# Rows of the second norm from transposes of y, with x added per token

### What is the reference?

```python
h = rmsnorm(h_res, pre_mix_g[l])
q_da, k_da, v_da, q_g, k_g, v_g, g_g, lr_g = split_cols(h @ w_in[l])
...                                   # differential attention and gated linear attention
y = jnp.concatenate([o_da, o_gla], axis=-1) @ w_out[l]
h_res = h_res + rmsnorm(y, post_mix_g[l])          # x1
h = rmsnorm(h_res, pre_ffn_g[l])                   # second norm: needs the rms of x1 per token
y = conv_ffn(h, w_up[l], conv_w[l], conv_b[l], w_down[l])
h_res = h_res + rmsnorm(y, post_ffn_g[l])
return h_res[:, N_META:]
```

### What does the change do?

The transposes take y (`y_T`, before scaling by its norm) instead of x1. Four of the eight groups stand between the output and the up projection, in place of dummy matmuls (`busy`), the other four between the first up chunks. x is loaded a second time in natural layout (two DMAs of 1 MB on ScalarE's queue). ScalarE only copies each transposed group; VectorE then makes x1 in natural layout in four pieces of 128x1024 (`add_rows`, y times its per-token factor plus x), and ScalarE squares and sums these four pieces (`natural_square`). The queries' token groups are regrouped to meta and two blocks of 128, `up_lo(0)` is moved ahead of the third `scale_y`, and the load of the last gain row is moved behind `up_hi(1)`.

```diff
@@ ScalarE
+            def load_rows(t):
+                act_e.dma_start(x_nat[:, t, :], x_rows[t * P:(t + 1) * P, :]).then_inc(x_nat_landed, 16)
+
+            load_rows(0)
...
+            load_rows(1)
             out_half(N_OUT - 1, 0)
...
+            def natural(n):
+                act_e.wait_ge(nat_full, n + 1)
+                copy(x1_nat[:, n % 2, (n // 2) * BANK:(n // 2 + 1) * BANK], psum[:, NAT_BANKS[n], :]).then_inc(nat_free, 1)
+            def natural_square(t, h):
+                act_e.wait_ge(nat_added, 2 * h + t + 1)
+                act_e.activation(x_nat[:, t, h * CHUNK:(h + 1) * CHUNK], x1_nat[:, t, h * CHUNK:(h + 1) * CHUNK], ACT.Square,
+                                 accum_out=x1_ss[:, t, h:h + 1]).then_inc(nat_squared, 1)
+            natural(0)
             act_e.wait_ge(eps_made, 1)
             act_e.wait_ge(y_sums_full, 1)
...
             split_hi(act_e, OUT1 // RAW, 3)
-            act_e.dma_start(g_row, post_ffn_g[0:1, :].to_broadcast([P, d_model])).then_inc(g_row_landed, 16)
+            natural(1)
+            natural(2)
...
-            def natural(n):
-                act_e.wait_ge(nat_full, n + 1)
-                src = psum[:, nat_bank(n), :]
-                act_e.activation(nat_junk[:, n * BANK:(n + 1) * BANK], src, ACT.Square, accum_out=x1_ss[:, n % 2, n // 2:n // 2 + 1])\
-                    .then_inc(nat_squared, 1)
-                copy(x1_nat[:, n % 2, (n // 2) * BANK:(n // 2 + 1) * BANK], src).then_inc(nat_free, 1)
...
             up_hi(0)
+            natural(3)
             up_hi(1)
...
-            natural(3)
+            natural(7)
             up_hi(14)
             up_hi(15)
             split_ahead_up(0, 4)
-            natural(4)
             split_ahead_up(0, 5)
-            natural(5)
+            natural_square(0, 0)
+            natural_square(1, 0)
             split_ahead_up(0, 6)
-            natural(6)
-            natural(7)
+            natural_square(0, 1)
+            natural_square(1, 1)
             split_ahead_up(0, 7)
             split_ahead_up(1, 0)
@@ VectorE
             for g in range(1, KT // 2):
+                if g == 1:
+                    up_lo(0)
                 scale_y(2 * g, 2 * g + 2, g + 2)
-                up_lo(2 * g - 2)
+                if g > 1:
+                    up_lo(2 * g - 2)
                 add_x(2 * g, 2 * g + 2, g + 2)
...
+            def add_rows(t, h):
+                dve.wait_ge(nat_free, 4 * h + 4)
+                dve.wait_ge(x_nat_landed, 32)
+                x1 = x1_nat[:, t, h * CHUNK:(h + 1) * CHUNK]
+                dve.scalar_tensor_tensor(out=x1, in0=x1, scalar=y_rstd[:, t:t + 1],
+                                         in1=x_nat[:, t, h * CHUNK:(h + 1) * CHUNK], op0=ALU.mult, op1=ALU.add)\
+                    .then_inc(nat_added, 1)
             split_ahead_up(0, 4)
+            for t in range(2):
+                add_rows(t, 0)
             split_ahead_up(0, 6)
-            dve.wait_ge(nat_squared, 8)
+            for t in range(2):
+                add_rows(t, 1)
+            dve.wait_ge(nat_squared, 4)
             dve.tensor_reduce(x1_rstd[:, 0:2], x1_ss[:], AX.X, ALU.add).then_inc(x1_ms_ready, 1)
             split_ahead_up(1, 0)
@@ TensorE
+            for kk in range(4):
+                mm = product(2, RAW - 1, kk, 0, KT - 4 + kk, NQ)
+            mm.then_inc(y_half_made, 1)
+            for kk in range(4):
+                if kk == 3:
+                    pe.wait_ge(y_summed, 2 + KT // 2)
+                    token_sums(0, y_acc[:, 0, :])
+                mm = product(3, RAW - 1, kk, 1, KT - 4 + kk, NQ)
+            mm.then_inc(chunk_used, 1)
+            natural(0)
             pe.wait_ge(y_squared, KT)
             token_sums(1, y_sq[:, 1, :]).then_inc(y_sums_full, 1)
-            busy(Y2_BANK, 2)
+            natural(1)
             pe.wait_ge(y_rstd_made, 1)
...
             mm.then_inc(row_full, 1)
-            busy(NAT_BANK, 6)
+            natural(2)
+            pe.wait_ge(nat_free, 1)
+            natural(3)
...
-            natural(0)
             for j in range(2, RAW):
                 project_chunk(pe, OUT1 // RAW, j, 2 * (j % 2), 0, NQ,
                               None if j % 2 else lambda k: pe.wait_ge(a_ready, KT + k + 1), k0=4 * (j // 2))
-                natural(j - 1)
-            natural(7)
-            pe.wait_ge(nat_free, 7)
+                if j < 6:
+                    pe.wait_ge(nat_free, j + 2)
+                    natural(j + 2)
+            pe.wait_ge(nat_free, 8)
             pe.wait_ge(halo_summed, 1)
```

More of the change, by code:

```diff
@@ L105, in gla_base, with trunk @@
     return 60 + 8 * hd
-def trunk(nc, features, columns, lr_columns, w_in, da_lambda, gate_rows, w_out, w_up, w_down, post_ffn_g,
+def trunk(nc, features, x_rows, columns, lr_columns, w_in, da_lambda, gate_rows, w_out, w_up, w_down, post_ffn_g,
           out):
@@ L213, in trunk @@
         y_rstd = sb("y_rstd", [P, 3])
-        x1_ss = sb("x1_ss", [P, 2, 4])
+        x1_ss = sb("x1_ss", [P, 2, 2])
         x1_rstd = sb("x1_rstd", [P, 3])
@@ L308, in trunk @@
         y_acc = tile(2, 2).rearrange("p (m t) -> p m t", m=2)[:, :, 0:NQ]
-        nat_junk = tile(8, KT)[:, 0:8 * BANK]
+        x_nat = tile(8, KT)[:, 0:2 * d_model].rearrange("p (t f) -> p t f", t=2)
         act = proj[:, 0:NF * seq]
@@ L364, in trunk @@
         y_scaled, x1_ready = sem("y_scaled"), sem("x1_ready")
-        nat_full, nat_free, nat_squared = sem("nat_full"), sem("nat_free"), sem("nat_squared")
+        x_nat_landed = sem("x_nat_landed")
+        nat_full, nat_free, nat_added, nat_squared = (
+            sem(n) for n in ("nat_full", "nat_free", "nat_added", "nat_squared"))
         row_copied = sem("row_copied")
@@ L442, in free @@
             return side_free[turn(step, n) % SIDE]
-        GROUPS = ((0, P), (P, 2 * P), (NQ - P, NQ))
+        GROUPS = (NM, NM + P, 0)
         SUMS = 260
-        def nat_bank(n):
-            return ROW_BANK if n == 7 else NAT_BANK
+        NAT_BANKS = (NAT_BANK, 0, 1, NAT_BANK, NAT_BANK, NAT_BANK, NAT_BANK, NAT_BANK)
         def chain(eng, s):
@@ L840, in _ @@
             up_hi(0)
+            natural(3)
             up_hi(1)
+            act_e.dma_start(g_row, post_ffn_g[0:1, :].to_broadcast([P, d_model])).then_inc(g_row_landed, 16)
             for k in range(2, 6):
@@ L846, in _ @@
             up_hi(7)
-            natural(0)
+            natural(4)
             up_hi(8)
@@ L850, in _ @@
             split_ahead_up(0, 1)
-            natural(1)
+            natural(5)
             up_hi(10)
@@ L854, in _ @@
             split_ahead_up(0, 2)
-            natural(2)
+            natural(6)
             up_hi(12)
@@ L1431, in spread @@
                 rows = rstd.shape[0]
-                last = cols.stop - cols.start
-                return pe.matmul(psum[:, bank, cols], rstd.broadcast_to([rows, P]), ident[0:rows, rows - last:rows],
+                return pe.matmul(psum[:, bank, cols], rstd.broadcast_to([rows, P]), ident[0:rows, 0:cols.stop - cols.start],
                                  start=True, stop=True)
@@ L1684, in _ @@
             await_split(pe, OUT1 // RAW - 1, RAW - 1)
[L1685 to L1688, removed]
             for b in range(SIDE):
@@ L1693, in token_sums, with natural @@
             def token_sums(n, squares):
-                for c, (a, b) in enumerate(GROUPS):
-                    mm = pe.matmul(psum[:, ROW_BANK, SUMS + c:SUMS + c + 1], squares[:, a:b], ones[:, 0:1],
-                                   start=(n == 0 and c == 0), stop=(n == 1 and c == 2))
-                return mm
-            pe.wait_ge(y_summed, 2 + KT // 2)
-            token_sums(0, y_acc[:, 0, :])
+                for c in (2, 0, 1):
+                    rows = NM if n == 1 and c == 2 else P
+                    a = GROUPS[c]
+                    mm = pe.matmul(psum[0:rows, ROW_BANK, SUMS + c:SUMS + c + 1], squares[:, a:a + rows], ones[:, 0:1],
+                                   start=(n == 0 and c == 2), stop=(n == 1 and c == 1))
+                return mm
+            def natural(n):
+                t0 = NM + (n % 2) * P
+                transposes(NAT_BANKS[n], [(kk * P, y_T[:, 4 * (n // 2) + kk, t0:t0 + P]) for kk in range(4)])\
+                    .then_inc(nat_full, 1)
+            for kk in range(4):
[8 more added lines that the diff above has]
+            natural(0)
             pe.wait_ge(y_squared, KT)
             token_sums(1, y_sq[:, 1, :]).then_inc(y_sums_full, 1)
-            busy(Y2_BANK, 2)
+            natural(1)
             pe.wait_ge(y_rstd_made, 1)
-            spread(ROW_BANK, slice(2 * P, NQ), y_rstd[:, 2:3])
-            for c in range(2):
-                mm = spread(ROW_BANK, slice(c * P, (c + 1) * P), y_rstd[:, c:c + 1])
+            spread(ROW_BANK, slice(0, NM), y_rstd[:, 2:3])
+            for t in range(2):
+                mm = spread(ROW_BANK, slice(NM + t * P, NM + (t + 1) * P), y_rstd[:, t:t + 1])
             mm.then_inc(row_full, 1)
-            busy(NAT_BANK, 6)
```

(6 more changed lines are left out.)

### Where does the old version spend its time?

One profiled execution on the slowest core, in us unless ns is written; L12 is line 12 of the kernel. 1 busy time (PEld: TensorE's weight loads), 2 busy tenths in 40 slices (PEclk: granted clock), 3 DMA queues, 4 the chain that ended last, 5 costly groups with the idle time before them and its releaser, 6 DMA issues.

```text
span 1216.0 us, 23728 instructions
## 1 busy us (share of the span) xinstructions
PE 1203.3 (99%) x8948; PEld 1145.3 (94%) x8948; DVE 662.5 (54%) x961; ACT 605.4 (50%) x908; POOL 478.2 (39%) x221
## 2 busy tenths in 40 slices
PE   9999999999999999999999999999999999999997
PEld 9999999999999999999999999999999988888885
DVE  7765555554565347766666666656656643232234
ACT  7544445455674447554445444444444544444444
POOL 1233333323424433444444444444444444444443
PEclk9999999999999999999999999999999999999999
DMA  9655554544536655566565565665655665665651
GB/s 330 201 156 156 141 161 143 148 130 132 153 124 197 193 164 159 173 189 182 178 185 177 177 188 174 188 186 168 193 181 169 191 203 184 199 191 189 197 166 70
DMA packets 175695, 212.31 MB, mean 175 GB/s; under 512 B 6688, under 2 KB 162720, under 8 KB 175520
## 3 DMA queue, kind: packets, MB, share of 16 engines
q1 hardware_dynamic: 175216, 210.32, 56.4%
q10 hardware_dynamic: 432, 1.34, 0.3%
HBM read 209.53 MB, written 2.10 MB: 174 GB/s over the span
## 4 chain that ended last, share of the span: by engine, by line
PE 95%; DVE 2%; ACT 2%; DMA 1%; issue 0%; SPq 0%; DVEq 0%; ACTq 0%
PE psum L416 69%; PE psum L1776 19%; PE psum L1416 1%; PE psum L1646 1%; DMA raw<-in_w_in 1%; PE psum L1476 1%; ACT w_hi L396 1%; PE psum L1804 0%; PE psum L1502 0%; PE psum L1736 0%; PE psum L1585 0%; DVE w_lo L400 0%; PE psum L1603 0%; PE psum L1503 0%; PE psum L1598 0%
## 5 line engine op out<-in xcount | busy, mean ns | idle before, releaser
L400 POOL TENSOR_TENSOR w_lo<-raw,w_hi 128x1024 fp32r<-128x1024 f32 x188 | 463.6, 2466 | 709.3 <-ACT w_hi L396 709.3
L416 PE MATMUL psum<-a_hi,w_hi 128*128 128x258 f32 (+1 forms) x2360 | 675.3, 286 | 0.9 <-ACT temp L594 0.8
L416 PE MATMUL psum<-a_lo,w_hi 128*128 128x258 f32 (+1 forms) x2360 | 673.8, 286 | 0.0
L416 PE MATMUL psum<-a_hi,w_lo 128*128 128x258 f32 (+1 forms) x2360 | 670.1, 284 | 0.0
L396 ACT ACTIVATE w_hi<-raw 128x1024 fp32r<-128x1024 f32 x391 | 411.5, 1059 | 471.6 <-PE psum L416 341.9
L400 DVE TENSOR_TENSOR w_lo<-raw,w_hi 128x1024 fp32r<-128x1024 f32 x204 | 268.7, 1318 | 412.9 <-ACT w_hi L396 411.7
L416 PEld LDWEIGHTS psum<-a_hi,w_hi 128*128 128x128 f32 x2360 | 448.3, 190 | 7.1 <-issue 4.3
L416 PEld LDWEIGHTS psum<-a_lo,w_hi 128*128 128x128 f32 x2360 | 448.5, 190 | 0.0
L416 PEld LDWEIGHTS psum<-a_hi,w_lo 128*128 128x128 f32 x2360 | 446.1, 189 | 0.1
L1306 DVE SCALAR_TENSOR_TENSOR proj<-proj,par 128x256 f32<-128x256 f32 x88 | 111.4, 1266 | 36.1 <-ACT proj L816 36.1
L1776 PE MATMUL psum<-w_hi,a_lo 128*128 128x512 f32 x336 | 130.7, 389 | 0.0
(11 more groups left out here) (234 smaller groups left out, 610.8 us busy)
## 6 DMA issues: line engine op xcount, KB each, us to landing
raw<-in_w_up SPq DMA_DIRECT2D x176, 512.0 KB, 3.6
raw<-in_w_in SPq DMA_DIRECT2D x95, 512.0 KB, 4.5
raw<-in_w_down SPq DMA_DIRECT2D x88, 512.0 KB, 4.1
raw<-in_w_out SPq DMA_DIRECT2D x32, 512.0 KB, 3.7
xT<-in_features SPq DMA_DIRECT2D x3, 544.0 KB, 7.6
temp<-in_post_ffn_g ACTq DMA_DIRECT2D x1, 1024.0 KB, 4.8
out<-proj SPq DMA_DIRECT2D x2, 512.0 KB, 2.7
out<-proj SPq DMA_DIRECT2D x4, 256.0 KB, 2.9
```

The source lines that it names most:

```text
L400: eng.tensor_tensor(w_lo[:, j % SPLIT, :], raw[:, j, :], w_hi[:, j % SPLIT, :], ALU.subtract)\
L416: mm = pe.matmul(psum[:, bank + m, 0:t1 - t0], w[:, j % SPLIT, cols], a[:, k, t0:t1], start=(k == 0 and step == 0), stop=(k == KT - 1 and ...
```

### How fast was the old version?

| | before |
|---|---|
| time, median of 3 | 1217.77 us |
| profiled execution: its own time / its span | 1217.71 us / 1216.0 us |
| TensorE (PE) busy | 1203.3 us, 99% |
| VectorE (DVE) busy | 662.5 us, 54% |
| ScalarE (ACT) busy | 605.4 us, 50% |
| GpSimd (POOL) busy | 478.2 us, 39% |
| chain that ended last | PE 95%, DVE 2%, ACT 2%, DMA 1% |
| mean granted TensorE clock | 0.998 of full speed |

### What was expected?

The prediction took TensorE, 99% busy, to bound the kernel. It summed 2.2 us saved on transposes and 5.5 us lost waiting for the second norm's factor to 1221.1 us, range 1217.0 to 1223.5.

### Faster or slower?

New time over old: 1.0072, so slower.

The changed kernel takes 1226.68 us (median of 6 runs, 1225.06 to 1228.12) against 1217.76 us before (6 runs, 1217.37 to 1217.99): 1.0072 times as long, 95% interval 1.0061 to 1.0082, or 8.9 us slower.

What follows compares the result with a forecast made beforehand.

Steps and rivals of the forecast that it cites:

- the sum of that chain: VectorE and ScalarE from 474.8 us through hold, adds, squares, splits, subtractions, root and reciprocals: factor at about 489.7 us.
- leaves about 3.3 us later than before: TensorE at the row of the norm of x1: comes at about 484.2 us, waits some 5.5 us.
- 1.4 us once: Allowance for VectorE's adds being held while GpSimd subtracts, at the start of the chain from 474.8 us.
- the 3.8 us that hold and adds had in the sum: Start of the chain on VectorE: hold 1.4 us, then first adds 2.4 us.
- The other steps: Rest of the chain to the factor: squares 1.25 each, splits 1.1 and 2.2, second adds 2.4, root 0.28, reciprocals 0.2 us.
- The saving of 2.2 us: First up iteration on TensorE: three groups of transposes taken out late, with the wait for ScalarE, worth about 2.2 us.
- a wait of 0.83 us: First up iteration: behind the transposes TensorE waited 0.83 us for ScalarE to empty the bank, until 480.26.
- 11.1 were forecast: After first adds: square 1.25, split 1.1, subtraction 1.22, adds 2.4, square 1.25, splits 2.2, root 0.28, subtraction 1.22, reciprocals 0.2.

Runs made afterwards that it cites:

- the first kernel with the adds as a block: Changed kernel with squares of x and the four adds as one block behind the second up iteration, transposed groups not moved: 1226.25 us (1.0068).

### Why was the prediction wrong, and what the runs showed?

The main cause of the loss: the change puts four adds of 128x1024 on VectorE, in two pairs between the subtractions that feed TensorE, ahead of the factor of the second norm. TensorE came to the spread of that factor at 486.7 us and idled 7.18 us, until 493.92. With the adds taken out (and the sum of squares made from x, so that nothing waits for them) the kernel took 1217.96 us instead of 1226.68, as the kernel before; with all four adds done, one at a time, in the third and fourth up iteration, again with squares of x, it took 1217.97. So 8.7 of the 8.9 us hang on the adds standing ahead of the factor; with squares of x alone and the adds left in place, 4.8 us went away.

What the prediction had right: the direction (slower), the place (TensorE waits at the spread of the second norm's factor), and the chain (adds, squares, splits and subtractions of VectorE and ScalarE that wait for each other). It forecast 3.3 us more, 1221.1 us with a range to 1223.5. The step that failed is the sum of that chain, with nothing behind it: the factor at about 489.7 us, after which TensorE "leaves about 3.3 us later than before". The factor came at 493.9 us, so the spread began 7.4 us later than before, 4.1 more than forecast, and the half clock behind it cost another 2.0 (6.1 us in the profiles, 0.4 of them a later start of that execution; by the medians the forecast was 5.6 us short).

- **The chain began later.** VectorE was taken as free for the adds at 474.8 us; it was free at 477.70, 2.9 us later: the up projection began 1.2 us later, and 1.7 us more came up behind its start. The four groups of transposes that are left are made one chunk later than their counterparts were, while ScalarE still copies them between the high parts; ScalarE waited 2.98, 0.99, 1.95 and 1.00 us for them, and the low parts and the subtraction ahead of the adds came late. With the groups one chunk earlier, and nothing else changed, the first pair of adds and the factor came 1.9 us earlier, counted from the start of the up projection.
- **The holds were larger.** The prediction allowed 1.4 us once. The first two adds took 4.62 us against 2.48 us for the last two, a hold of 2.1 (0.8 more than the 3.8 us that hold and adds had in the sum); and the subtraction ahead of the reciprocal took 2.53 instead of 1.22 us, a hold of 1.3. In both cases GpSimd was subtracting at the time. The other steps took 0.9 us less than their sum, so that the factor was 2.9 + 0.8 + 1.3 - 0.9 = 4.1 us later than forecast.
- **The half clock was missing.** After 7.18 us of idleness TensorE's granted clock was 0.77 on average in 485 to 500 us. The spread took 1.39 instead of 0.78 us and the next 15 matmuls 3.31 instead of 1.91: 2.0 us. With dummy products that kept TensorE busy through the wait, and the same late factor, the kernel took 1224.92 us, 1.8 less.
- **The saving of 2.2 us was not there, but this cost nothing in the changed kernel.** The prediction let TensorE come to the spread at 484.2 us, because it drops four of eight groups of transposes and a wait of 0.83 us. It came at 486.7, as before (486.6). From the start of the up projection to there TensorE saved 1.1 us; it waited 1.4 us for the late low parts. The up projection began 1.2 us later: 0.4 us already stood in the output projection, no more than profiled executions differ by, and 0.7 us are six products that sum over tokens and now stand ahead of the last three products of the output projection (446.27 to 446.96 us). All this only shortens the wait: the spread starts when the factor comes. In a pair of kernels whose adds stood elsewhere, where TensorE did not wait for the factor over 0.5 us, the groups one chunk earlier took the time from 1226.25 to 1223.94 us, and TensorE needed 33.1 us from the start of the up projection to the spread, against 34.8 without that move and 35.7 in the kernel before. In the changed kernel the same move brought TensorE 1.5 us earlier to the spread and the factor 1.9 us earlier, counted from the same start; the wait stayed at 6.9 us, and the median fell by 1.1 us, within the spread of the runs.

The order in the chain was priced about rightly: from the end of the first pair of adds to the factor it took 11.5 us, 1.3 of them the second hold, and 11.1 were forecast. With the split, root and reciprocal moved ahead of what they need not wait for, and all the work kept, the factor came 6.2 us earlier and the time was 1221.97 us. With squares that do not wait for the adds, but the reduction still behind the adds on VectorE, it was 1221.91 us, and TensorE still waited 2.7 us: it is enough that the adds stand ahead in program order. A factor of x1 itself needs the adds ahead of it; the best time measured with it was the 1221.97 us of the other order.

Moving the adds away as one block was no cure: 1226.25 us, with a 7.02 us block on VectorE and a wait of 5.7 us for a low part. A chunk takes TensorE about 2.9 us, and VectorE makes every second low part, so what counts is how long VectorE stops at a stretch.

Left open: the profiled execution of the changed kernel regains 2.2 us in the up loop (the 9.4 us behind the spread shrink to 7.2 at the down projection), since its matmuls follow each other a little faster: 2169 start between 700 and 960 us, 2159 in the kernel before, at a granted clock of 1.00 in both. The change's edits alone do not bring this: of the eight other kernels tried, all variants of the changed one, only the one with squares of x alone shows 2169, the seven others 2159. Both are quick executions of their kernels (1225.31 us in a spread of 1225.06 to 1228.12, and 1220.10, the lowest, in one up to 1223.50). What makes the difference stays open. It may be part of why the six runs of the changed kernel spread over 3.1 us and those of before over 0.6.

### What carries over to other kernels?

Work that is moved off an engine's critical stretch has to be followed to the engine that takes it over: there, ask what stands behind it in program order, not how busy the engine is on average (VectorE was 54% busy). Put long elementwise pieces singly between the subtractions or copies that feed TensorE: here four single adds cost nothing, while a block of four made a wait of 5.7 us. Put the short end of a reduction (root, reciprocal) ahead of prefetch work. When an engine copies in program order between other duties, moving its producer by one chunk moves all these duties (here by 1.9 us).

### What did the runs show of the hardware that was not expected?

- A wait of 7.18 us of TensorE brought the half clock, which ended at about 498.5 us, 4.6 us after TensorE had begun to work again. A wait of 2.7 us (with squares of x) left the clock in 485 to 500 us at 0.89, and waits of 1.2 us (with the other order) left it at 1.00. One profile shows the lower clock without a long wait: in 440 to 455 us, around the small products between two projections and with no wait of TensorE over 0.3 us listed, the mean clock was 0.89 in the first kernel with the adds as a block and 1.00 in all the others.
- VectorE's instructions with two inputs in SBUF are held behind a GpSimd subtraction, not slowed: a long and a short one lose the same. A single add took 3.42 us instead of 1.24, and in the kernel before a low part of 128x258 took 2.65 instead of 0.48: 2.2 us more each, and each began 2.3 us ahead of the end of a GpSimd subtraction. It goes both ways: beside the block of adds GpSimd's subtractions took 3.45 and 3.37 us instead of 2.39. The Trainium skill, page SBUF — State Buffer, section "SBUF: two separate sides", says that the port pair that both engines share is an exclusive lock held for a whole instruction and that the loser fully blocks; the trace agrees, with the 2.2 us for each held instruction.
